# Decoder layer with routed experts: expert selection moved one step later, rank and router moved in among the shared expert's matmuls

### What does this kernel compute?

```python
h = LayerNorm(ALPHA * x + cat @ w_out)            # cat: RMS-normed attention and convolution
scores = sigmoid(h @ router_w); sel = scores + router_bias
gscore = sum(top_k(sel by 8 groups of 8, 2)); keep the 4 best groups
eidx = top_k(sel in kept groups, 6)
w = scores[eidx] / sum(scores[eidx]) * 2.5
shared = (silu(h @ ws_gate) * (h @ ws_up)) @ ws_down
# routed: every expert gets its tokens, in order of token, in blocks; rank = place of a token in its expert's list
y = LayerNorm(ALPHA * h + routed + shared)
```

### What was edited?

In a loop step VectorE selects the experts of the tile of the step before, after it has split the transposed rows of this one, instead of selecting this tile's at the end of the step. TensorE does rank and router after the first half of the down product (even steps) or after five of the eight chunks of gate and up (odd steps), and the rest of the product after the router. The work behind the loop is reordered in the same way. No operation is added or removed.

```diff
--- before.py
+++ after.py
@@ -1340,6 +1340,7 @@
                 if first:
                     split_w(range(n_w - 1, n_w))
                 else:
+                    pick(i - 1)
                     ranks(i - 1)
                 residual(i + 1)
                 split_cat(i + 2, k)
@@ -1352,16 +1353,16 @@
                     place(i - 1)
                 if k == 1:
                     activate(m, psU)
-                pick(i)
 
             steps(dve, step)
             split_h(LAST - 1, psT[:])
+            pick(LAST - 2)
             ranks(LAST - 2)
-            place(LAST - 2)
             residual(LAST)
             normalise(LAST, 2, True)
+            place(LAST - 2)
+            split_h(LAST, psA[:])
             pick(LAST - 1)
-            split_h(LAST, psA[:])
             activate(SHARED - 2, psU)
             ranks(LAST - 1)
             place(LAST - 1)
@@ -1461,14 +1462,14 @@
                     last = nc.tensor.transpose(out[:, f * P:(f + 1) * P], hid[:, f * P:(f + 1) * P], ident[:])
                 last.then_inc(S["hidT"], 1)
 
-            def down(m, out):
+            def down(m, out, halves=range(2)):
                 pe.wait_ge(S["hid_lo"], m + 1)
-                for hf in range(2):
+                for hf in halves:
                     cols = slice(hf * 512, (hf + 1) * 512)
                     for f in range(FC):
                         last = three(out[:, cols], hdh[:, f, :], hdl[:, f, :], dnh[:, f, cols], dnl[:, f, cols],
                                      f == 0, f == FC - 1)
-                last.then_inc(S["down"], 1)
+                return last
 
             def router(i):
                 pe.wait_ge(S["hT_lo"], i + 1)
@@ -1502,20 +1503,24 @@
                 else:
                     after(pe, S["acc"], i - 1)
                 transpose_h(i, k, psT)
-                if not first:
+                if first:
+                    pe.wait_ge(S["w_lo"], n_w - 1)
+                    router(i)
+                else:
                     project(i + 1, 1 - k, 1)
+                    pe.wait_ge(S["hT_lo"], i + 1)
                     if k == 0:
                         pe.wait_ge(S["hid_lo"], m + 1)
-                    rank(i - 1)
-                    pe.wait_ge(S["hT_lo"], i + 1)
-                    if k == 0:
-                        down(m, psT)
-                else:
-                    pe.wait_ge(S["w_lo"], n_w - 1)
-                router(i)
-                if k == 1:
-                    after(pe, S["hid"], m)
-                    gate_up(psU[:], range(KC)).then_inc(S["gu"], 1)
+                        down(m, psT, (0,))
+                        rank(i - 1)
+                        router(i)
+                        down(m, psT, (1,)).then_inc(S["down"], 1)
+                    else:
+                        after(pe, S["hid"], m)
+                        gate_up(psU[:], range(0, 5))
+                        rank(i - 1)
+                        router(i)
+                        gate_up(psU[:], range(5, KC)).then_inc(S["gu"], 1)
                 logits(i)
                 if first:
                     pe.wait_ge(S["w_lo"], n_w)
@@ -1524,13 +1529,14 @@
             project(LAST, 0, 0)
             pe.wait_ge(S["acc"], LAST - 2)
             transpose_h(LAST - 1, 1, psT)
+            project(LAST, 0, 1)
+            pe.wait_ge(S["hT_lo"], LAST)
+            pe.wait_ge(S["hid"], SHARED - 2)
+            gate_up(psU[:], range(0, 4))
             rank(LAST - 2)
-            project(LAST, 0, 1)
             router(LAST - 1)
-            pe.wait_ge(S["hid"], SHARED - 2)
-            gate_up(psU[:], range(0, 3))
+            gate_up(psU[:], range(4, 5))
             logits(LAST - 1)
-            gate_up(psU[:], range(3, 5))
             pe.wait_ge(S["wo_act"], TILES)
             transpose_h(LAST, 2, psA)
             gate_up(psU[:], range(5, KC)).then_inc(S["gu"], 1)
@@ -1543,12 +1549,12 @@
             gate_up(psC[:, 0:512], range(3, KC)).then_inc(S["gu"], 1)
             pe.wait_ge(S["score"], TILES)
             rank(LAST)
-            down(SHARED - 2, psA)
+            down(SHARED - 2, psA).then_inc(S["down"], 1)
             hidden_T(LAST, SHARED - 1, psU)
 
             pe.wait_ge(S["pay"], TILES)
             nc.tensor.matmul(psR[0:NE, 0:1], macc[:], oneb[:, 0:1], start=True, stop=True).then_inc(S["blocks_pe"], 1)
-            down(SHARED - 1, psC)
+            down(SHARED - 1, psC).then_inc(S["down"], 1)
             pe.wait_ge(S["blocks_dve"], 1)
             nc.tensor.matmul(psR[0:NE, 256:256 + NE], onesq[:], kd[:], start=True, stop=True).then_inc(S["blocks_pe"], 1)
             pe.wait_ge(S["blocks_dve"], 2)
```

### What did one profiled run look like?

How to read it: one execution, slowest core, us unless ns; L and a number is a source line. 1 busy time by engine, 2 the same in 40 slices (tenths; PEclk the granted TensorE clock), 3 DMA queues, 4 the chain that set the end, 5 groups by cost and what they waited for, 6 DMA issues and landing times.

```text
span 2158.7 us, 37047 instructions
## 1 busy us (share of the span) xinstructions
PE 2056.4 (95%) x11574; PEld 1728.6 (80%) x11574; DVE 1412.8 (65%) x2788; ACT 1244.0 (58%) x2169; POOL 635.8 (29%) x659
## 2 busy tenths in 40 slices
PE   8999999999989999969999999999999999999984
PEld 6777787787767777758888888898988888888773
DVE  6444444444667777776777777677767777767657
ACT  6344344343543444436777777677667777766655
POOL 2111111111013332442534444445443333333200
PEclk9999999999999999989999999999999999999997
DMA  5101101010463433467999999999999999999983
GB/s 218 60 31 37 44 30 37 31 39 32 174 240 130 143 129 133 141 218 218 299 296 301 281 311 284 281 298 286 295 286 290 290 295 289 287 279 280 293 311 120
DMA packets 118605, 433.78 MB, mean 201 GB/s; under 512 B 36272, under 2 KB 40880, under 8 KB 90192
## 3 DMA queue, kind: packets, MB, share of 16 engines
q1 hardware_dynamic: 80656, 309.94, 39.0%
q0 software_dynamic: 37872, 122.90, 24.3%
HBM read 328.44 MB, written 106.51 MB: 201 GB/s over the span
## 4 chain that ended last, share of the span: by engine, by line
PE 38%; DMA 6%; issue 4%; POOL 4%; ACT 1%; DVE 1%; DVEq 1%; SPq 0%; POOLq 0%; ACTq 0%
PE ex_psU L2190 15%; PE ex_psU L2192 7%; PE ex_psX L2176 4%; PE ex_psY L2170 4%; PE ex_psY L2168 4%; PE ex_psY L2169 4%; DMA entries<-table 4%; POOL acc_d L1773 2%; POOL ex_xg L1790 1%; DMA ex_xg<-h_d,entries 1%; PE ex_psY L2221 1%; DMA acc_d<-ex_y,ex_rows 1%; DMA ex_t<-acc_d 1%; POOL ex_rows L1766 0%; ACT ex_scratch L1930 0%
## 5 line engine op out<-in xcount | busy, mean ns | idle before, releaser
L2190 PE MATMUL ex_psU<-ex_xs,ex_guh 128*128 128x384 f32 (+5 forms) x2016 | 624.6, 373 | 3.5 <-issue 3.4
L2192 PE MATMUL ex_psU<-ex_xs,ex_gul 128*128 128x192 f32 (+5 forms) x2016 | 523.6, 260 | 0.0
L2190 PEld LDWEIGHTS ex_psU<-ex_xs,ex_guh 128*128 128x128 f32 x2016 | 379.3, 188 | 53.2 <-issue 21.4
L2192 PEld LDWEIGHTS ex_psU<-ex_xs,ex_gul 128*128 128x128 f32 x2016 | 385.2, 191 | 1.4
L1790 POOL DMA_INDIRECT ex_xg<-h_d,entries x128 | 158.0, 1234 | 481.8 <-issue 220.9
L1773 POOL DMA_INDIRECT acc_d<-ex_y,ex_rows x128 | 216.3, 1690 | 199.5 <-ACT ex_y L1853 153.2
L1853 ACT ACTIVATE ex_y<-ex_psY,ex_use 128x512 f32<-128x512 f32 (+5 forms) x256 | 171.1, 682 | 41.9 <-PE ex_psY L2221 26.1
L1985 DVE TENSOR_TENSOR ex_gu<-ex_psU,ex_lo 128x512 f32<-128x512 f32 (+5 forms) x136 | 82.7, 608 | 171.8 <-ACT ex_lo L1813 171.7
L2168 PE MATMUL ex_psY<-ex_dnh,ex_hdh 128*128 128x512 f32 (+3 forms) x432 | 179.4, 415 | 9.2 <-DVE ex_hdl L2002 5.8
L1813 ACT ACTIVATE ex_lo<-ex_psU 128x512 f32<-128x512 f32 (+5 forms) x136 | 71.6, 527 | 181.5 <-PE ex_psU L2192 172.9
L2014 DVE TENSOR_TENSOR ex_xs<-ex_psX,ex_xs 128x512 fp32r<-128x512 f32 (+5 forms) x125 | 130.6, 1045 | 65.5 <-ACT ex_xs L1842 64.7
(11 more groups left out here) (413 smaller groups left out, 4259.1 us busy)
## 6 DMA issues: line engine op xcount, KB each, us to landing
mi_g_raw<-w_experts SPq DMA_DIRECT2D x96, 1024.0 KB, 8.1
mi_g_place<-w_experts SPq DMA_DIRECT2D x96, 1024.0 KB, 8.0
mi_xr<-xT SPq DMA_DIRECT2D x17, 512.0 KB, 3.6
acc_d<-de_acc SPq DMA_DIRECT2D x17, 512.0 KB, 2.9
h_d<-de_h POOLq DMA_DIRECT2D x17, 512.0 KB, 3.8
de_cr<-cat SPq DMA_DIRECT2D x16, 512.0 KB, 4.3
de_xr<-x_rows SPq DMA_DIRECT2D x16, 512.0 KB, 3.7
hT_d<-de_hT SPq DMA_DIRECT2D x8, 1024.0 KB, 3.9
```

Of the source, the lines that this page charges most:

```text
L2190: nc.tensor.matmul(psU[:, f, half, 0:2 * n].rearrange("p (s n) -> p s n", s=2), guh[:, b, kc, c0:c0 + P], rows_split(e)[:, kc, :, 0:n], st ...
L2192: last = nc.tensor.matmul(psU[:, f, half, 0:n], gul[:, b, kc, c0:c0 + P], rows_split(e)[:, kc, 0, 0:n], start=False, stop=(kc == KC - 1))
```

### How fast was the old version?

| | |
|---|---|
| median of 3 executions | 2155.15 us (2153.55 to 2159.5) |
| profiled execution, own time / span | 2160.44 / 2158.7 us |
| mean granted clock of TensorE | 0.983 |
| PE busy | 2056.4 us, 95% |
| DVE busy | 1412.8 us, 65% |
| ACT busy | 1244.0 us, 58% |
| PE, DVE busy from 650 to 900 us (in the dense loop) | 234.6, 189.0 us of 250 |

### What was expected?

The prediction took the ring of waits through TensorE and VectorE to bound the dense stage. It summed 3.2 us a pair, 23 us in seven, and about 3 us in the tail to 26 us: 2181 us, range 2170 to 2191.

### Did it help?

New time over old: 1.0212, so slower.

The changed kernel takes 2200.84 us (median, 2199.02 to 2207.61) against 2156.11 us of the kernel before: ratio 1.0212, 95% interval 1.0185 to 1.0239. It is slower by 44.7 us, beyond the forecast range.

The account below looks back on a forecast made before the run.

Parts of the forecast that it names:

- A ring of waits closes each step, and in even steps VectorE's chain sets its length: Dense stage, seven pairs of 38.6 us: projection, rank, counts, residual, split, next projection; the even-step projection waits 1.31 us.
- Even steps 1.4 us longer: Even loop steps: six down matmuls, 0.24 us each, ahead of rank delay residual and split with nothing to hide it, +1.4 us.
- Odd steps 1.8 us longer, 23 us in seven pairs: Odd loop steps: fifteen gate-and-up matmuls ahead of rank, 3.6 us, 1.8 hidden and 1.8 added; 3.2 us a pair.
- The sum, 26 us: Whole dense stage: 23 us in seven pairs of steps and about 3 us in the tail, 26 us slower.
- a loss of granted clock: TensorE: longer pauses might cost some granted clock, which widens the range upward; no size given.
- The tail costs 3 us: Work behind the loop: twelve matmuls precede rank, 12 x 0.24, about 3 us.
- The selection, moved behind the split, is harmless, since it ends before the later rank: VectorE: the selection, under 4.6 us, moves behind the split but ends before the later rank.
- The other side, 2139 us: If the selection before the split makes VectorE late, short waits and 1.31 us go, 2.3 us a pair; faster 0.06.
- The short waits for the router's copy and the counts: TensorE: waits of about 0.5 us each are taken away, but lie beside the ring and buy nothing.

### Why was the prediction right in its direction and too small in its size?

The change made the kernel 44.7 us slower (2200.8 against 2156.1 us), and the forecast was 26 us slower, 2181 us. **The main cause is the place of rank on TensorE.** Each tile's rank matmuls were moved behind 6 matmuls of the shared expert in even steps (those of the down product) or 15 in odd steps (those of gate and up). On VectorE the counts, to which the rank result is added, wait for them; the residual stands behind the counts, the split of the next tile's `cat` behind the residual, and TensorE's next projection waits for that split. This ring of waits closes each step. With TensorE's new order alone, the selection left where it was, the kernel took 2200.3 us, the whole loss; with the router alone moved and rank left in its place it took 2156.9 us, no loss at all (ratio 1.0002). The 43 us between the two are rank's place, and they hold both of its effects: the longer ring (26 us in the loop), and matmuls at half clock behind TensorE's longer waits (which cost some 12 us more in the loop than before).

Point by point:

- *A ring of waits closes each step, and in even steps VectorE's chain sets its length.* Right. From the residual to the next projection it is 5.5 us before and after, and all that delays rank in an even step lengthens the step. A pair of steps took 38.2 us at full clock and 38.9 on average, where 38.6 was stated; nothing hangs on it.
- *Even steps 1.4 us longer.* Right: at full clock they went from 18.66 to 20.06 us, from one projection's start to the next.
- *Odd steps 1.8 us longer, 23 us in seven pairs.* The mechanism is right, the size too small: they went from 19.50 to 21.86 us, 2.4 longer, and seven pairs cost 26.3 us. The forecast put the end of TensorE's own work in such a step at 763.1 us, with the split ready at 761.3, so that 1.8 us of rank's delay would be hidden. In the trace of the kernel before the split does end at 761.3, but the projection starts at 762.38 without a wait:

```profile
760.04 1.22 DVE L1189 TENSOR_TENSOR mi_xl<-de_cr,mi_xh 128x1024 fp32r<-128x1024 f32 x1
...
762.38 0.48 PE L1426 MATMUL de_psA<-mi_gh,mi_xh 128*128 128x512 f32 x1
```

Only 1.1 us were there to hide a delay of fifteen matmuls 0.23 us apart, 3.4 us.

- *The sum, 26 us.* This is the step that failed: it had no term for TensorE's clock. The forecast named a loss of granted clock as something that might widen the range, and gave it no price. TensorE's waits for the split grew to 2.2 us and 2.8 us, one in every step, where there had been 1.3 us in every second one. The granted clock in the loop fell from 0.98 to 0.93, and behind such a wait twelve matmuls of the next projection started 0.43 us apart in place of 0.23. Half clock cost 17.1 us in the changed loop and 5.5 us in the loop before, so the missing term is about 12 us. In the profiles the terms are then 26.3 us (ring), 11.6 (clock, in the loop) and 6.8 (tail). Their sum, 44.7, equals the measured difference of the medians in part by chance: the profiled spans differ by 38.9 us only, with 3.3 us more ahead of the loop and 9.2 us less in the expert stage, neither of which follows the change.
- That the waits bring the half clock about was tested: with 8 filler matmuls, whose result is overwritten, put into each wait, the clock in the loop was 1.00 and the ring as long as in the changed kernel. The kernel took 2182.0 us, 18.3 us less than the kernel of the same TensorE order run beside it. This is near the forecast in part by luck: the filler also took away half clock that the kernel before has, while ring and tail cost more than was forecast.
- Why the lost time is not hidden by the wait for VectorE: the matmuls at half clock are those of the projection, which lie on the ring themselves. Transposes, ScalarE's rounding, rank and residual all stand behind them. An odd step with such a stretch took 24.53 us in place of 21.86.
- *The tail costs 3 us.* It cost 6.8 us in the profiles, at a granted clock of 0.85 in place of 0.92, with matmuls at half clock behind a wait of 5.26 us for the last tile's rows (3.30 before). How much of the 6.8 is rank's place and how much the clock stays open: with the router alone moved the same stretch was 4.6 us longer than before, and the kernel no slower.
- *The selection, moved behind the split, is harmless, since it ends before the later rank.* True in the whole change, but narrowly: in an even step it ended at 798.88 us and rank started at 798.89. On its own it is a second cause that the first one covers: with VectorE's order alone changed the kernel took 2180.4 us, 26 us more than before, the counts now waiting for the selection's end. For the same reason putting rank back in the changed kernel's loop brought only 20 us (2180.7). The two parts, 46 and 26 us alone, do not add: together they cost 45, since VectorE waits for the later of the two.
- *The other side, 2139 us, by an earlier split of the transposed rows and a router without waits.* It did not come. The short waits for the router's copy and the counts (0.5 us each) did go when the router was moved alone; TensorE's wait for the split of `cat` grew in their place from 9.2 us to 14.4 us in 655 to 900 us, and the time stayed.

### What carries over to other kernels?

Before a small operation is slid behind "free" work on its engine, follow what waits for it, across engines and through the fixed order of each: here a matmul pair of 0.3 us carried the residual and the next tile's operand with it. Two operations on different engines that join at a third can each be the bound, so undo them one at a time and together. Where a change lengthens a pause of TensorE that comes in every step, price the clock too: compare steps at full clock with steps that hold a stretch at half clock, before and after, and try filler matmuls in the pause. Filler measures all of the half clock in the loop, also what was there before the change.

### What did the runs show of the hardware that was not expected?

Pauses of 2.2 and 2.8 us in steps of 20 to 25 us, TensorE otherwise busy, came with stretches at half clock (0.50, matmul starts 0.43 us apart) in nine of the loop's fourteen steps, while pauses cut to at most 0.95 us gave 1.00 through 293 us. The length of the longest pause alone does not order the kernels: with a pause of 1.31 us in every second step (the kernel before) three of fourteen steps held such a stretch, with 2.06 us (the router alone moved) also three, with 1.8 us in every second step and 1.0 us in the others (VectorE's order alone changed) five. The price was 17.1 us in the changed loop, against 5.5 before, and doing useless work in the pauses won nearly all of it back.
